# Gates of the last 64 tokens through the DRAM grid, in the last quarter of the experts

**Profiler page.** One profiled execution on the slowest core, in us unless ns is written; L12 is line 12 of the kernel. 1 busy time (PEld: TensorE's weight loads), 2 busy tenths in 40 slices (PEclk: granted clock), 3 DMA queues, 4 the chain that ended last, 5 costly groups with the idle time before them and its releaser, 6 DMA issues.

```text
span 1878.6 us, 37381 instructions
## 1 busy us (share of the span) xinstructions
PE 1856.1 (99%) x12427; PEld 1646.2 (88%) x12427; DVE 1449.9 (77%) x2801; ACT 998.4 (53%) x1578; POOL 1034.2 (55%) x508
## 2 busy tenths in 40 slices
PE   8999999999999999999999999999999999999998
PEld 7999998888888888887789999988888888888887
DVE  6757998899878977797765489977886678666866
ACT  4354565555555555554465645555555555555553
POOL 3877557767776676100063575677787777771000
PEclk8999999999999999999998999999999999999999
DMA  8987657889888988787632576567787778777764
GB/s 345 362 270 252 209 135 185 231 225 247 236 235 231 278 229 242 245 282 233 228 112 85 173 243 191 137 157 183 184 204 184 192 189 219 189 190 213 228 191 140
DMA packets 222024, 399.45 MB, mean 213 GB/s; under 512 B 84192, under 2 KB 131680, under 8 KB 221536
## 3 DMA queue, kind: packets, MB, share of 16 engines
q1 hardware_dynamic: 137856, 383.21, 63.1%
q0 software_dynamic: 55296, 0.22, 7.3%
q10 hardware_dynamic: 28768, 14.68, 2.7%
HBM read 382.11 MB, written 15.93 MB: 212 GB/s over the span
## 4 chain that ended last, share of the span: by engine, by line
PE 93%; DVE 3%; DMA 1%; ACT 1%; issue 1%; POOL 0%; DVEq 0%; SPq 0%; ACTq 0%; POOLq 0%
PE bank L685 36%; PE bank L670 18%; PE bank L675 9%; PE bank L649 6%; PE bank L654 6%; PE bank L650 6%; PE bank L716 1%; PE bank L704 1%; PE bank L732 1%; PE bank L529 1%; DVE w_lo L1451 1%; PE bank L509 1%; DMA raw<-in_v_panels 1%; PE bank L511 1%; PE bank L510 1%
## 5 line engine op out<-in xcount | busy, mean ns | idle before, releaser
L1421 POOL DMA_INDIRECT gates_of_tile<-g_t,place x384 | 754.4, 1964 | 321.3 <-DMA gates_of_tile<-g_t,place 145.7
L1029 ACT CAST w_hi<-raw 128x1024 fp32r<-128x1024 f32 (+1 forms) x603 | 630.2, 1046 | 346.9 <-DMA raw<-in_v_panels 124.6
L1451 DVE TENSOR_TENSOR w_lo<-raw,w_hi 128x1024 fp32r<-128x1024 f32 x488 | 597.1, 1224 | 230.7 <-PE bank L685 107.4
L670 PE MATMUL bank<-act_two,w_hi 128*128 128x512 f32 x1536 | 379.3, 389 | 0.0
L1390 POOL TENSOR_TENSOR w_lo<-raw,w_hi 128x1024 fp32r<-128x1024 f32 (+2 forms) x115 | 272.8, 2376 | 145.5 <-PE bank L530 57.3
L670 PEld LDWEIGHTS bank<-act_two,w_hi 128*128 128x128 f32 x1536 | 288.3, 188 | 59.8
L685 PE MATMUL bank<-w_hi,wt_hi 128*128 128x512 f32 x1024 | 324.2, 397 | 3.7 <-DVE w_lo L1451 2.5
L685 PE MATMUL bank<-w_lo,wt_hi 128*128 128x512 f32 x1024 | 317.8, 391 | 0.0
L685 PE MATMUL bank<-w_hi,wt_lo 128*128 128x512 f32 x1024 | 317.0, 390 | 0.0
L649 PE MATMUL bank<-act_two,w_hi 128*128 128x256 f32 x984 | 246.3, 288 | 0.0
L650 PE MATMUL bank<-act_two,w_hi 128*128 128x256 f32 x984 | 241.2, 283 | 0.0
(11 more groups left out here) (260 smaller groups left out, 1908.9 us busy)
## 6 DMA issues: line engine op xcount, KB each, us to landing
raw<-in_u_panels SPq DMA_DIRECT2D x256, 512.0 KB
raw<-in_v_panels SPq DMA_DIRECT2D x256, 512.0 KB
raw<-in_panels SPq DMA_DIRECT2D x81, 512.0 KB
ada<-in_ada_rows SPq DMA_DIRECT2D x56, 512.0 KB
arena<-in_ada_rows SPq DMA_DIRECT2D x40, 512.0 KB, 6.8
gates_of_tile<-zero ACTq DMA_DIRECT2D x2, 4096.0 KB, 21.6
arena<-gates_of_tile SPq DMA_DIRECT2D x32, 256.0 KB
gates_of_tile<-g_t,place POOLq DMA_INDIRECT x384
```

The lines of the kernel that those rows point to most:

```text
L670: pe.matmul(bank[:, 0:2 * T], w_hi[:, hi_slot, w], act_two[:, :, a], start=(k == 0), stop=False, skip_group_check=True)
L1029: nc.scalar.copy(w_hi[:, slot, 0:width], raw[:, slot, 0:width]).then_inc(hi_done, 1)
L1421: pool.indirect_dma_start(grid, bass.IndirectOffsetOnAxis(place[:, n:n + 1], 0), kept[:, n:n + 1], None, compute_op=ALU.add).then_inc(adde ...
L1451: dve.tensor_tensor(w_lo[:, lo_slot, 0:width], raw[:, slot, 0:width], w_hi[:, slot, 0:width].bitcast(F32), ALU.subtract).then_inc(lo_done, 1)
```

**Starting point.**

| | us |
|---|---|
| median of 3 runs | 1881.94 (1876.82 to 1886.25) |
| span of the profiled execution | 1878.6 |
| PE (TensorE products) busy | 1856.1, 99% |
| DVE (VectorE) busy | 1449.9, 77% |
| POOL (GpSimd) busy | 1034.2, 55% |
| ACT (ScalarE) busy | 998.4, 53% |
| POOL, indirect adds (384) | 754.4, 1964 ns each |

**Computes.**

```python
def peer_mixer(h, w_q, subkeys, u_tab, v_tab):      # per chunk of 128 tokens
    ...
    expert = ia * PEER_KEYS + ib
    g = jax.nn.softmax(best_s, axis=-1).astype(xc.dtype)
    act = jax.nn.gelu(jnp.einsum("chkd,cd->chk", u_tab[expert], xc), approximate=False) * g
    return jnp.einsum("chk,chkd->cd", act, v_tab[expert])
...
    for i in range(DEPTH):
    ...
        x = x + g2[:, None, :] * peer_mixer(h, peer_q_w[i], peer_subkeys[i], peer_u[i], peer_v[i])
```

**Modification.** A fourth set of 64 tokens is added into the DRAM grid. The last quarter then comes whole from the grid, so pass 2 has no blocks by products: 36 blocks a layer instead of 40. The grid of the second tile of tokens becomes as wide as that of the first (128 tokens), and before iteration 6 of pass 2 SyncE waits for sets 2 and 3. The places of the fourth set are worked out beside those of the third, in another bank. Several small tensors move into one, which makes room for the places of the fourth set; those lines of the diff are cut.

```diff
 TURN = (11, 13)
 SCATTER = 13
-BACK = {12: (0, 1), 15: (2,)}
+BACK = {12: (0, 1), 15: (2, 3)}
 FIRST = KEYS // 8
 SET = 64
-SETS = 3
-BLOCKS = 40
+SETS = 4
+BLOCKS = 36
 NTH = (12, 20, 24)
-QUARTER_READ = (16, 28, 36, 40)
-BY_GRID = (2, 4, 6)
+QUARTER_READ = (16, 28, 36, 36)
+BY_GRID = (2, 4, 8)
 FETCH_FROM = 6
...
     ctx = ExitStack()
     grid0 = [nc.dram_tensor(f"gates_of_tile0_{l}", (KEYS * KEYS * P, 1), F32, kind="Internal").ap() for l in range(2)]
-    grid1 = [nc.dram_tensor(f"gates_of_tile1_{l}", (KEYS * KEYS * SET, 1), F32, kind="Internal").ap() for l in range(2)]
+    grid1 = [nc.dram_tensor(f"gates_of_tile1_{l}", (KEYS * KEYS * P, 1), F32, kind="Internal").ap() for l in range(2)]
     with ctx:
...
         YB = ps[2:6]
         GB = ps[6:8]
-        BACK_BANK = (SC[0], SC[1], STAT)
+        BACK_BANK = (SC[0], SC[1], STAT, ps[5])
         BC = (SC[0], SC[1], STAT, SC[0], SC[1])
...
                     to = arena[:, (quarter % 2 * QUART + 4 * n) * T:(quarter % 2 * QUART + 4 * n + 4) * T].rearrange(
                         "p (a t) -> p a t", t=T)
-                    by_key = lambda grid, w: grid.rearrange("(p a t) o -> p a (t o)", p=P, t=w)[:, a:a + 4]
-                    sp.dma_start(to[:, :, 0:tokens], by_key(grid0[l], P)[:, :, 0:tokens]).then_inc(s_grid, 16)
+                    by_key = lambda grid: grid.rearrange("(p a t) o -> p a (t o)", p=P, t=P)[:, a:a + 4]
+                    sp.dma_start(to[:, :, 0:tokens], by_key(grid0[l])[:, :, 0:tokens]).then_inc(s_grid, 16)
                     if quarter == 3:
-                        sp.dma_start(to[:, :, P:P + SET], by_key(grid1[l], SET)).then_inc(s_grid, 16)
+                        sp.dma_start(to[:, :, P:T], by_key(grid1[l])).then_inc(s_grid, 16)
 
...
                     with sp.Fori(0, first) as it:
                         mix_loads(q, it)
-                    sp.wait_ge(added[q], 16 * SET * (l + 1))
+                    for g in ((0,), (1,), (2, 3))[q]:
+                        sp.wait_ge(added[g], 16 * SET * (l + 1))
                     if q:
...
                     with pe.Fori(0, BY_GRID[q]) as it:
                         mix_body(q, it, False)
-                    with pe.Fori(BY_GRID[q], 8) as it:
-                        mix_body(q, it, True)
+                    if BY_GRID[q] < 8:
+                        with pe.Fori(BY_GRID[q], 8) as it:
+                            mix_body(q, it, True)
                 with pe.Fori(0, 7) as it:
...
                         col = 1 - e + g % 2
                         i = nc.scalar.activation(row_start[p, c], bank[p, SET:2 * SET], ACT.Identity,
-                                                 bias=tok[p, col:col + 1], scale=float(KEYS * (P if g < 2 else SET)))
+                                                 bias=tok[p, col:col + 1], scale=float(KEYS * P))
                     if g == 2:
...
                         row_starts(g)
                     if j == CLEAR_AT[1]:
-                        clear(grid1, 3 * QUART * SET // P, KEYS * SET // P, s_zero1)
+                        clear(grid1, 3 * QUART, KEYS, s_zero1)
                     split_hi(f"ahead{l}", j + HI_LEAD)
...
 
                 for q in range(3):
-                    with act.Fori(0, BY_GRID[q]) as it:
+                    with act.Fori(0, min(BY_GRID[q], 7)) as it:
                         mix_body(q, it, False, False)
-                    with act.Fori(BY_GRID[q], 7) as it:
-                        mix_body(q, it, False, True)
-                    mix_body(q, 7, True, True)
+                    if BY_GRID[q] < 7:
+                        with act.Fori(BY_GRID[q], 7) as it:
+                            mix_body(q, it, False, True)
+                    mix_body(q, 7, True, BY_GRID[q] < 8)
 
...
                 pool.wait_ge(s_zero1, 16 * (l + 1))
                 for g in range(SETS):
-                    grid = (grid0, grid0, grid1)[g][l]
+                    grid = (grid0, grid1)[g // 2][l]
                     pool.wait_ge(place_ready, SETS * l + g + 1)
...
                     dve.wait_ge(gates_kept, SETS * l + g + 1)
                     bank, c = BACK_BANK[g], slice(g * SET, (g + 1) * SET)
-                    dve.scalar_tensor_tensor(out=place[:, c], in0=bank[:, 0:SET], scalar=float(P if g < 2 else SET),
+                    dve.scalar_tensor_tensor(out=place[:, c], in0=bank[:, 0:SET], scalar=float(P),
                                              in1=row_start[:, c], op0=ALU.mult, op1=ALU.add).then_inc(place_ready, 1)
...
                         sum_products(it * 4 + (96 * l + 32 * q + 2 * s + 2), PAN[1], it * 4 + (2 * s + 1))
                         if by_matmul:
-                            add_gates(q + 1, it * 2 + (24 * l + NTH[q] + s + 1), token0)
+                            add_gates(q + 1, it * 2 + ((BLOCKS - FIRST) * l + NTH[q] + s + 1), token0)
                         if end and s:
...
 
                 for q in range(3):
-                    with dve.Fori(0, BY_GRID[q]) as it:
+                    with dve.Fori(0, min(BY_GRID[q], 7)) as it:
                         mix_body(q, it, False, False)
-                    with dve.Fori(BY_GRID[q], 7) as it:
-                        mix_body(q, it, False, True)
-                    mix_body(q, 7, True, True)
+                    if BY_GRID[q] < 7:
+                        with dve.Fori(BY_GRID[q], 7) as it:
+                            mix_body(q, it, False, True)
+                    mix_body(q, 7, True, BY_GRID[q] < 8)
 
```

More of the change, by code:

```diff
@@ L134, in program @@
         vec = sb("vec", [P, V_N])
-        eps = sb("eps", [P, 1])
+        small = sb("small", [P, 30])
+        eps = small[:, 0:1]
         crow = sb("crow", [P, D])
         mod = sb("mod", [P, 96])
-        ada_sum = sb("ada_sum", [P, 4])
-        gain = sb("gain", [P, KB])
+        ada_sum = small[:, 2:6]
+        gain = small[:, 22:30]
         raw = sb("raw", [P, RAW, D])
@@ L163, in program @@
         ident_b = sb("ident_b", [P, P], BF16)
-        warm_to = sb("warm_to", [P, 1])
+        warm_to = small[:, 1:2]
         act32 = ring_g[:, 0:2048]
@@ L205, in program @@
         place = sb("place", [P, SETS * SET], I32)
[L206 to L209, removed]
+        tok = small[:, 6:9]
+        smax = small[:, 9:15].rearrange("p (e t) -> p e t", t=2)
+        ssum = small[:, 15:21].rearrange("p (e t) -> p e t", t=2)
+        gqk = small[:, 21:22]
         topv = arena[:, 0:TT * 2 * TOPK]
@@ L283, in program @@
         s_zero = sem("gate_grid_zeroed")
-        s_zero1 = sem("gate_grid_of_last_set_zeroed")
+        s_zero1 = sem("gate_grid_of_tile1_zeroed")
         added = [sem(f"gates_of_set{g}_added") for g in range(SETS)]
@@ L1035, in warm @@
             def warm(func):
-                nc.scalar.activation(warm_to[:], eps[:], func)
+                nc.scalar.activation(warm_to, eps, func)
             def squares(t, half=None):
@@ L1047, in rms_of @@
                 act.wait_ge(sum_ready, n)
-                nc.scalar.activation(rms[:, 0:TT], STAT[:, 0:TT], ACT.Sqrt, bias=eps[:], scale=1.0 / D
+                nc.scalar.activation(rms[:, 0:TT], STAT[:, 0:TT], ACT.Sqrt, bias=eps, scale=1.0 / D
                                      ).then_inc(rms_ready, 1)
@@ L1272, in root @@
             def root(sums, col, width, dims, done):
-                nc.scalar.activation(rms[:, col:col + width], sums, ACT.Sqrt, bias=eps[:], scale=1.0 / dims).then_inc(done, 1)
+                nc.scalar.activation(rms[:, col:col + width], sums, ACT.Sqrt, bias=eps, scale=1.0 / dims).then_inc(done, 1)
             def latent_squares(n, k0, blocks):
@@ L1397, in select_panels @@
                     split_lo(f"ahead{l}", j)
-            pool.iota(tok[:], [[SET, 3]], -SET, 1, allow_small_or_imprecise_dtypes=True).then_inc(tokens_ready, 1)
+            pool.iota(tok, [[SET, 3]], -SET, 1, allow_small_or_imprecise_dtypes=True).then_inc(tokens_ready, 1)
             pool.wait_ge(s_const, 48)
@@ L1486, in gains @@
                 sc = mod_col(l, s0 + 1)
-                dve.scalar_tensor_tensor(out=gain[:], in0=mod[:, sc:sc + KB], scalar=1.0, in1=vec[:, g0:g0 + KB],
+                dve.scalar_tensor_tensor(out=gain, in0=mod[:, sc:sc + KB], scalar=1.0, in1=vec[:, g0:g0 + KB],
                                          op0=ALU.add, op1=ALU.mult)
@@ L2006, in attention @@
                 add_to_x("mla_out", 1, 3)
-            dve.memset(eps[:], EPS)
+            dve.memset(eps, EPS)
             dve.memset(zero[:].bitcast(F32), 0.0)
@@ L2025, in _ @@
             dve.drain()
-            dve.scalar_tensor_tensor(out=gain[:], in0=scales, scalar=1.0, in1=vec[:, V_TOK:V_TOK + KB],
+            dve.scalar_tensor_tensor(out=gain, in0=scales, scalar=1.0, in1=vec[:, V_TOK:V_TOK + KB],
                                      op0=ALU.add, op1=ALU.mult).then_inc(gains0, 1)
```

**Outcome.** The kernel now needs 12.1% more time.

The changed kernel takes 2108.18 us (median of 4 runs, 2099.44 to 2112.78), the kernel before 1879.38 us in the same comparison: a ratio of 1.1214, 95% interval 1.1173 to 1.1255, so about 229 us slower. The profiled execution after has a span of 2097.6 us, against 1878.6 us before.

What follows compares the result with a forecast made beforehand. The prediction took PE, busy 99% of the span, as the bound, giving way to SyncE's wait for POOL's adds at one place. Its terms: 1882 + 236 (stand) - 13 (scattering) + 6 (restart) = 2111 us, between 2070 and 2155.

Steps and rivals of the forecast that it cites:

- The cause: Before the last quarter's gate fetch, SyncE must wait for the fourth set too, with PE's panel loads issued behind that wait.
- The slack: From the end of POOL's adds to the fetch: 29 and 26 us to spare, where a set more needs about 165.
- The way out that the prediction weighed: Adds speed up enough to be done by the fetch, only the scattering goes: 1869 us; chance of faster 0.02.
- The pace in the stand: POOL's adds while PE stands still: 2.0 us each, some 53 open, at least 105 us; 118 us a layer taken.
- The stand of PE and the restart: PE stands still for nearly all of SyncE's wait, 236 us in all; restarting the panel ring adds 6 us.
- The gain: Eight removed scattering blocks of 16 products on PE, at 98 ns a weight load, give back 13 us at most.
- The sum: Whole kernel: 1882 + 236 - 13 + 6 = 2111 us; chance of slower 0.97.

**Why the prediction was right on the cause and the sum, and wrong on several of its terms.**

**The cause.** SyncE fetches the gates of the last quarter of the experts when POOL's indirect adds have landed, and issues the panels of PE behind that wait, in one program order. With a fourth set of 64 adds POOL is not done in time: SyncE waited 111.5 and 123.6 us in the two layers, and PE stood still 224.4 us in all, in a kernel that lost 229 us. With all 512 adds made, but the fourth set going to a grid that nobody reads, PE's work ended at 1866.6 us, 8 us earlier than before the change (one profiled execution each). With those adds left out the kernel took 1872.1 us. So neither the load of more adds nor any other part of the change costs the time; the wait does.

**The slack.** The prediction read from the trace that the adds end 29 and 26 us ahead of the fetch in the two layers, and that a set takes about 170 us. That decides the sign: an engine busy 55% of the span is still the limit when one result of it comes due at a fixed point. The share of busy time hid this; the distance from the end of the adds to the fetch showed it. In layer 0 the reading held: the third set ended 29 us before SyncE came to the wait. In layer 1 it was too kind. The 167 us taken for a set there belonged to 62 adds; all 64 had taken 172.5 us. After the change that set took 177.2 us, and 16 us were left. So 52 and 58 adds were still to start when SyncE came, where the prediction counted 53, and the waits differ accordingly. The way out that the prediction weighed, adds done by the fetch, was further off than the "twice their shortest pace" it gave: 64 adds in 29 us are 0.45 us each, less than a third of the shortest, 1.55 us.

**The pace in the stand.** Predicted was 2.0 us an add once PE, VectorE and the panel loads stand still, and 118 us a layer. The trace has 2.04 us an add (65.2 us for 32) and waits of 235.1 us in all, against 236. The pace was right, its parts were not: the estimate put 0.42 us of idle between adds and none for their landing, and the trace has 0.26 and 0.22 us. That the sum met the measured one so closely is luck in part: 53 adds gave 105 us by the prediction's own working, and it took 118 without a term for the other 13. By the measured pace, 52 and 58 adds and 3 us for the last landing make 109 and 121 us, against 111.5 and 123.6 measured. The Trainium skill, "Perfetto Trace Analysis", section "GPSIMD Engine Instruction", says to time GPSIMD's instructions by the spacing of their starts and not by the duration shown. The trace agrees for these adds: records of 1.55 us, but a start every 1.86 us, and one add in 2.04 us with the landings.

**The stand of PE and the restart.** The prediction set PE's stand equal to the wait, 236 us, and added 6 us for refilling the ring of panels. Measured, PE worked for 13.5 and 14.6 us into the wait on panels already loaded, and the refill after it took 8.8 and 8.5 us; so the stand is 224.4 us with the refill in it, 4.6 and 6.1 us a layer less than the wait. What came on top has another reason. PE's timeline after the change shows the first panel product after the stand in layer 0, and the next one (start, us, what):

```profile
905.30 3.78 PE L672 MATMUL bank<-act_two,w_hi 128*128 128x512 f32 x8 [106.85 <-ACT w_hi L1032]
...
913.51 1.98 PE L672 MATMUL bank<-act_two,w_hi 128*128 128x512 f32 x8
```

The first panel step took 8.2 us (905.30 to 913.51), the next 5.5 (to 919.02): 2.7 us lost, and 2.2 us in layer 1, 4.9 us in all. The stretches by engine in the kernel after (PE, weight loads, DVE, ACT, POOL, granted clock, DMA) name the reason:

```profile
790.00:896.00 106.00, 8.45 (x42) 6.82 (x40) 4.62 (x6) 0.38 (x1) 79.61 (x51) 0.55 0.20 0
906.00:910.00 4.00, 4.00 (x14) 3.32 (x13) 2.39 (x5) 3.21 (x7) 0.00 (x0) 0.50 1.04 390
915.00:935.00 20.00, 20.00 (x105) 17.14 (x104) 14.70 (x20) 11.04 (x18) 0.00 (x0) 1.00 1.01 335
```

After PE had stood idle for 106.9 us the granted clock was at its lower level of 1.2 GHz (0.50), and it was back at 2.4 GHz (1.00) by 915 us. The mean granted clock of this execution, 0.941, is thus the trace of the stands; what the lower clock cost in work is these 4.9 us. Stand and restart together are 229.3 us where the prediction had 242.

**The gain, the term furthest off.** The prediction priced the eight removed blocks of scattering products at 13 us at most, from 98 ns for each weight load, and put the whole 13 into its sum. Measured, with the adds of the fourth set left out, the gain is 4.3 us (2.4 to 6.2). The rows of weight loads and products overlap, so neither duration is a distance; on the chain of waits a block of 16 products took 0.48 us, 30 ns a product. The Trainium skill, "TensorE: Matmul & The Clock Gate", section "Back-to-back issue gap", gives an issue floor of about 25 ns for up to 64 columns. The 30 ns here lie close to it, though every product brings weights of its own.

**The sum.** 1879.4 + 224.4 + 4.9 - 4.3 = 2104 us from the measured terms, against 2108 measured and 2111 predicted. The stand was read in the fastest of the four runs (2099.4 us); in profiled spans, 1869.7 us without the adds of the fourth set and 229.3 us make 2099.0 against 2097.6. The forecast came closer than its terms: too much stand and too much gain, 13 and 9 us, cancelled for the most part.

**What stays open.** With only 16 of the 64 adds of the fourth set made and waited for, the kernel took 1913.5 us, 18 us more than the same reasoning gave. The third set of layer 1 took 188.6 us there and 172.5 us before, which used up the slack ahead of the fourth set. In that third set 42 of the 64 adds took over 2.3 us, against 29 before; what makes an add long is said below. Why more of them were long in one run than in another was not settled.

**To carry to other kernels.**

Before work moves to an engine with idle time, read when its result is due: here the distance from the last add to the fetch was 29 us, and the new work 170 us. Look at what else is queued behind the wait that will now be late; 16 panels a layer issued ahead of it, instead of behind, took 34 us off PE's stand of 224 and, in a single run, 37 us off the time. Price removed products by their distance on the chain of waits, not by the durations of overlapping records.

**What the runs showed of the hardware beyond the expected.**

An indirect add of POOL has a record of 1.54 to 1.58 us when VectorE is idle at its start, and up to 2.6 us otherwise. In the kernel before, the 42 adds that found VectorE idle took 1.54 to 1.58 us, although the panel loads went on (DMA share 0.69 to 0.89 over the sets). Of the 197 that began while VectorE made a low part of a panel (`w_lo`, 1.22 us), 193 took what was left of that instruction and 1.42 us more, within 0.03 us, and never less than 1.54 us; the other four were 1.1 us shorter. Three adds of layer 1, and the two instructions of VectorE (kernel before; start, us, what):

```profile
1654.33 1.54 POOL L1421 DMA_INDIRECT gates_of_tile<-g_t,place  x1 [0.30 <-issue]
1656.18 1.86 POOL L1421 DMA_INDIRECT gates_of_tile<-g_t,place  x1 [0.30 <-issue]
1658.34 2.46 POOL L1421 DMA_INDIRECT gates_of_tile<-g_t,place  x1 [0.30 <-issue]
...
1655.39 1.23 DVE L1451 TENSOR_TENSOR w_lo<-raw,w_hi 128x1024 fp32r<-128x1024 f32 x1 [1.19 <-issue]
...
1658.16 1.23 DVE L1451 TENSOR_TENSOR w_lo<-raw,w_hi 128x1024 fp32r<-128x1024 f32 x1 [0.62 <-PE bank L675]
```

The first add began between two instructions of VectorE; for the second 0.44 us were left of one, for the third 1.05 us. So the added length goes with VectorE's work and not with the transfers. No run took that work away to prove it. The Trainium skill, "SBUF — State Buffer", section "Who interferes with whom", says that VectorE and GpSimd share a port pair, which one of them blocks for the other; the trace agrees: these adds end a fixed 1.42 us after VectorE's instruction.

Longer adds are half of what a set takes more beside the other engines: in layer 0 the third set took 170 us, 121 of them in adds, and by an estimate from the pace in the stand it would take 130 us alone (64 times 2.04), 99 of them in adds. The other half is idle time between the adds, and its cause was not tried.

The kernel with the fourth set added to a grid that nobody reads did not end with PE, at 1866.6 us, but took 1894.4 us. POOL's program waits after every eight adds until they have landed, whoever reads them, and the last one began at 1888.4 us.
